# Gate projections of two blocks computed inside their attentions, with silu made from a hyperbolic tangent

**Profile.** How to read it: one execution, slowest core, us unless ns; L and a number is a source line. 1 busy time by engine, 2 the same in 40 slices (tenths; PEclk the granted TensorE clock), 3 DMA queues, 4 the chain that set the end, 5 groups by cost and what they waited for, 6 DMA issues and landing times. The chain is left out here.

```text
span 3192.7 us, 35648 instructions
## 1 busy us (share of the span) xinstructions
PE 2924.4 (92%) x14270; PEld 2282.5 (71%) x14270; DVE 1034.9 (32%) x1727; ACT 1019.8 (32%) x1439; POOL 1162.7 (36%) x379
## 2 busy tenths in 40 slices
PE   8999999999989988889999899877899789999998
PEld 6887788886688767668878587344787436678876
DVE  2110216997334431431110300555300635431101
ACT  3331222234444223233321322244122444143312
POOL 4443443444363346144444442100344011444442
PEclk9999999999999999999999899877999889999999
DMA  4222231243100233122222124000223001122221
GB/s 153 104 92 92 79 119 66 100 144 125 67 1 28 106 119 119 40 79 92 92 95 103 42 103 160 33 3 1 83 102 125 1 24 40 66 92 92 98 87 66
DMA packets 40847, 258.01 MB, mean 81 GB/s; under 512 B 4128, under 2 KB 5536, under 8 KB 13088
## 3 DMA queue, kind: packets, MB, share of 16 engines
q1 hardware_dynamic: 37136, 248.09, 21.9%
q10 hardware_dynamic: 3600, 8.39, 0.7%
HBM read 243.88 MB, written 12.58 MB: 80 GB/s over the span
## 5 line engine op out<-in xcount | busy, mean ns | idle before, releaser
L207 POOL TENSOR_TENSOR weights_lo<-weights_raw,weights_hi 128x2048 fp32r<-128x2048 f32 x201 | 940.8, 4681 | 1567.5 <-ACT weights_hi L198 1567.5
L228 PE MATMUL psum<-x_hi,weights_hi 128*128 128x512 f32 (+1 forms) x2560 | 1009.3, 394 | 100.3 <-DVE x_lo L331 54.5
L229 PE MATMUL psum<-x_lo,weights_hi 128*128 128x512 f32 (+1 forms) x2560 | 1003.0, 392 | 0.0
L230 PE MATMUL psum<-x_hi,weights_lo 128*128 128x512 f32 (+1 forms) x2560 | 1002.2, 391 | 0.0
L198 ACT ACTIVATE weights_hi<-weights_raw 128x2048 fp32r<-128x2048 f32 x202 | 386.6, 1914 | 833.3 <-PE psum L230 725.8
L228 PEld LDWEIGHTS psum<-x_hi,weights_hi 128*128 128x128 f32 x2560 | 489.3, 191 | 217.8 <-issue 84.9
L230 PEld LDWEIGHTS psum<-x_hi,weights_lo 128*128 128x128 f32 x2560 | 489.1, 191 | 100.9
L229 PEld LDWEIGHTS psum<-x_lo,weights_hi 128*128 128x128 f32 x2560 | 489.8, 191 | 98.9
L377 DVE SCALAR_TENSOR_TENSOR arena<-arena,psum 128x512 f32<-128x512 f32 x66 | 45.4, 688 | 554.8 <-PE psum L230 554.8
L228 PE MATMUL psum<-h_hi,weights_hi 128*128 (+1 forms) x528 | 207.7, 393 | 7.7 <-PEq L342 7.7
L229 PE MATMUL psum<-h_lo,weights_hi 128*128 (+1 forms) x528 | 207.2, 392 | 0.0
(11 more groups left out here) (258 smaller groups left out, 3068.1 us busy)
## 6 DMA issues: line engine op xcount, KB each, us to landing
weights_raw<-in_stream SPq DMA_DIRECT2D x202, 1024.0 KB, 4.8
keep_gates<-arena ACTq DMA_DIRECT2D x24, 256.0 KB, 2.0
arena<-keep_gates SPq DMA_DIRECT2D x3, 2048.0 KB, 9.6
arena<-in_na_bias SPq DMA_DIRECT2D x1, 3584.0 KB, 12.9
arena<-in_x_t SPq DMA_DIRECT2D x2, 1024.0 KB, 8.0
keep_x<-arena ACTq DMA_DIRECT2D x1, 2048.0 KB, 8.5
keep_yc<-arena SPq DMA_DIRECT2D x1, 2048.0 KB, 7.0
arena<-keep_yc SPq DMA_DIRECT2D x1, 2048.0 KB, 14.0
```

Source lines behind the costliest of these rows:

```text
L207: K.nc.gpsimd.tensor_tensor(K.wlo[:, 1 - slot, :, :], K.raw[:, 1 - slot, :, :], K.whi[:, 1 - slot, :, :].bitcast(F32), ALU.subtract).then_ ...
L228: K.nc.tensor.matmul(out, whi, xhi, start=start, stop=False)
L229: K.nc.tensor.matmul(out, whi, xlo, start=False, stop=False)
L230: return K.nc.tensor.matmul(out, wlo, xhi, start=False, stop=stop)
```

**Starting point.**

| | before |
|---|---|
| median of three runs | 3190.18 us (3188.05 to 3190.51) |
| profiled execution, its own time | 3194.44 us |
| its span | 3192.7 us |
| mean granted TensorE clock | 0.954 |
| TensorE matmul busy | 2924.4 us (92%) |
| VectorE / ScalarE / GpSimd busy | 1034.9 / 1019.8 / 1162.7 us |
| weight tiles loaded | 202 of 1024 KB, 4.8 us to landing |

**Reference program.**

```python
# block 2: every part is a column range of one projection
h = rms_norm_2(x, norm_w)
rq, rk, rv, rg, nq, ng, ck, cv, sk, sv, wk, wv, gl = jnp.split(h @ w_in, SPLIT_POINTS, axis=-1)
o_ret = rms_norm_2(retention(heads(rq), heads(rk), heads(rv)), ret_norm_w)
y_ret = o_ret * jax.nn.silu(rg)
o_nsa = gates[0] * o_cmp + gates[1] * o_slc + gates[2] * o_win      # gates = sigmoid(gl + b_gate)
y_nsa = o_nsa * jax.nn.silu(ng)
x = x + jnp.concatenate([y_ret, y_nsa], axis=-1) @ w_out

# block 3
q_na, k_na, v_na, q_lat, kv_lat, k_rope, g_a, g_b = jnp.split(x @ w_in, offs, axis=-1)
y_a = neighbourhood_attention_2d(q_na, k_na, v_na, rpb) @ w_branch_na
y_b = latent_attention(q_lat, kv_lat, k_rope, ...) @ w_branch_mla
merged = sigmoid(g_a + b_a) * y_a + sigmoid(g_b + b_b) * y_b
m = merged @ w_out
```

**Patch.** Four tiles of `in_2` (the gates rg and ng) and eight of `in_3` (g_a and g_b) leave their projections and are computed in the attentions `nsa` and `na`: each half tile (one bank, 24 matmuls) in two pieces of 12, which stand between the attention's own matmuls at the slots listed. Bank 7 takes them, so the attention's own output has one bank in place of two. ScalarE evacuates each half, and only then makes the next tile's high part. For block 2, silu(z) is made as (tanh(z/2) + 1) z/2, with VectorE doing the last step; for block 3 the sigmoids move to the merge. As the split x has to stay until then in the memory that was scratch, scratch moves to the arena, and x itself is stored to HBM at the start of each projection and read back in an attention.

```diff
+class FillTiles:
+    BANK = 7
+    STEPS = 2
...
+    def products(self, pe, x, part):
+        K, s = self.K, self.K.s
+        for piece, slot in enumerate(self.slots):
+            if slot != (x, part):
+                continue
+            f, step = piece // self.STEPS, piece % self.STEPS
+            g, j = self.first + f // 2, f % 2
+            if step == 0:
+                if j == 0:
+                    pe.wait_ge(s("lo_ready").sem, g + 1)
+                if f >= 1:
+                    pe.wait_ge(s("fill_taken").sem, s("fill_taken").at(f))
+            for k in range(KC // self.STEPS * step, KC // self.STEPS * (step + 1)):
+                last = three_products(K, K.ps[:, self.BANK, :], K.whi[:, g % 2, 8 * j + k, :], K.wlo[:, g % 2, 8 * j + k, :],
+                                      K.xhi[:, k, :], K.xlo[:, k, :], k == 0, k == KC - 1)
+            if step == self.STEPS - 1:
+                last.then_inc(s(("first_done", "tile_done")[j]).sem, 1)
+
+    def take(self, act, x):
+        K, s = self.K, self.K.s
+        for f in range(self.halves):
+            if self.taken_at[f] != x:
+                continue
+            g = self.first + f // 2
+            wait_bank(K, act, g, f % 2)
+            self.take_half(act, f, K.ps[:, self.BANK, :]).then_inc(s("fill_taken").sem, s("fill_taken").n())
+            if f % 2 == 0:
+                split_hi(K, act, g + 1, (g + 1) // 2 + 1, (g + 1) % 2, 1)
+
+    def gate(self, dve, x):
...
+                dve.wait_ge(s("fill_taken").sem, s("fill_taken").at(f + 1))
+                self.gate_half(dve, f)
...
-def phase_attention_pairs(K, label, pairs, p_unit, pt_unit, load=None):
+def phase_attention_pairs(K, label, pairs, p_unit, pt_unit, load=None, fill=None, x_back=False):
...
+    OUTS = 1 if fill else 2
...
-                if c >= 2 and i == 0 and b == 0:
-                    pe.wait_ge(s("att_out").sem, s("att_out").at(c - 1))
+                if c >= OUTS and i == 0 and b == 0:
+                    pe.wait_ge(s("att_out").sem, s("att_out").at(c - OUTS + 1))
...
             scores(0)
             scores(1)
+            if fill:
+                fill.products(pe, -1, 2)
             for x in range(n):
                 turn(x)
+                if fill:
+                    fill.products(pe, x, 0)
                 if x + 2 < n:
                     scores(x + 2)
+                if fill:
+                    fill.products(pe, x, 1)
                 if x >= 1:
                     product(x - 1)
+                if fill:
+                    fill.products(pe, x, 2)
             product(n - 1)
...
-                if c >= 0 and x == ends[c] + 2:
+                if c >= 0 and x == ends[c] + OUTS:
                     evacuate(c)
+                if fill:
+                    fill.gate(dve, x)
...
                 copy(x)
                 if x + 2 < n:
                     exponential(x + 2)
+                if fill:
+                    fill.take(act, x)
...
+    def take_gate(act, f, bank):
...
+        nc.scalar.activation(A[:, 52 + f % 2, :], bank, ACT.Tanh, scale=0.5)
+        return nc.scalar.activation(A[:, units[f], :], bank, ACT.Copy, scale=0.5)
+
+    def make_silu(dve, f):
+        z = A[:, units[f], :]
+        nc.vector.scalar_tensor_tensor(z, A[:, 52 + f % 2, :], 1.0, z, ALU.add, ALU.mult).then_inc(
+            s("fill_gated").sem, s("fill_gated").n())
...
+    slots = [((11 * p) // 4, 2) for p in range(16)]
+    phase_attention_pairs(K, "nsa", pairs, (A, 16), (A, [48, 50]), load,
+                          fill=FillTiles(K, "gates_2", slots, take_gate, make_silu), x_back=True)
...
+    def act(act, t, g, slot):
+        for c in range(24 + 4 * t, 28 + 4 * t):
+            nc.scalar.activation(A[:, c, :], A[:, c, :], ACT.Sigmoid).then_inc(s("gate_ready").sem, s("gate_ready").n())
...
-    def load_bias(sp):
+
+    def spill_x(sp):
         sp.dma_start(A[:, 40:54, :], K.dram["na_bias"]).then_inc(s("na_bias_in").sem, 16)
+        sp.dma_start(K.dram["keep_x"], A[:, 0:8, :]).then_inc(s("spilled").sem, s("spilled").n(16))
...
-    phase_stream(K, "in_3", names, pe=pe, act=act, presplit=0, load_next=load_bias)
+    phase_stream(K, "in_3", names, pe=pe, act=act, presplit=0, load=spill_x, load_next=wait_loads)
...
+    def take_gate(act, c, bank):
+        return nc.scalar.activation(A[:, 24 + c, :], bank, ACT.Identity, bias=K.vec("b_gate_3", c))
+    slots = [(-1, 2), (-1, 2)] + [(x, part) for x in range(15) for part in range(2)]
+    phase_attention_pairs(K, "na", pairs, (A, 0), (A, [6, 54]), fill=FillTiles(K, "gates_3", slots, take_gate))
```

More of the change, by code:

```diff
@@ L50 @@
     ("ffn2_in", 22), ("ffn2_out", 11),
-    ("rqk_2", 4), ("rv_2", 2), ("mid_2", 8), ("v_2", 1), ("out_2", 4),
-    ("qk_3", 4), ("v_3", 2), ("rest_3", 10), ("branches_3", 4), ("out_3", 4),
+    ("rqk_2", 4), ("rv_2", 2), ("mid_2", 4), ("v_2", 1), ("gates_2", 4), ("out_2", 4),
+    ("qk_3", 4), ("v_3", 2), ("rest_3", 2), ("gates_3", 8), ("branches_3", 4), ("out_3", 4),
     ("ffn3_in", 22), ("ffn3_out", 11),
@@ L1624, with __init__, load, lows @@
 PMAX, PSUMS, PRSUM = 728, 736, 744
-def phase_attention_pairs(K, label, pairs, p_unit, pt_unit, load=None):
+class FillTiles:
+    BANK = 7
+    STEPS = 2
+    def __init__(self, K, name, slots, take_half, gate_half=None, gate_after=2):
+        self.K, self.name, self.take_half, self.gate_half = K, name, take_half, gate_half
+        self.first, self.halves = FIRST_TILE[name], 2 * TILES[name]
+        self.slots = slots
+        assert len(slots) == self.STEPS * self.halves
+        self.taken_at = {f: slots[self.STEPS * f + self.STEPS - 1][0] for f in range(self.halves)}
+        self.gated_at = {f: x + gate_after for f, x in self.taken_at.items()}
+    def load(self, sp):
+        stream_load(self.K, sp, self.name)
+    def lows(self, pool):
+        stream_split_lo(self.K, pool, self.name)
+    def products(self, pe, x, part):
[26 more added lines that the diff above has]
+    def gate(self, dve, x):
+        s = self.K.s
+        for f in range(self.halves):
+            if self.gate_half and self.gated_at[f] == x:
+                dve.wait_ge(s("fill_taken").sem, s("fill_taken").at(f + 1))
+                self.gate_half(dve, f)
@@ L1654, in turned @@
     def turned(x):
-        at = pt_unit[1] + 2 * (x % 2)
+        at = pt_unit[1][x % 2]
         return pt_unit[0][:, at:at + 2, :]
@@ L1659, in scores_bank @@
         return 2 * (x % 2)
+    OUTS = 1 if fill else 2
     def out_bank(c):
-        return 6 + c % 2
+        return 6 + c % OUTS
     def cols(at, x):
@@ L1671, in _ @@
                 load(sp)
+            if x_back:
+                sp.dma_start(A[:, 0:8, :], K.dram["keep_x"]).then_inc(s("x_back").sem, s("x_back").n(16))
+            if fill:
+                fill.load(sp)
+            if x_back:
+                sp.wait_ge(s("x_back").sem, s("x_back").at(16))
+        @block.gpsimd
+        def _(pool):
+            if fill:
+                fill.lows(pool)
         @block.tensor
@@ L1793, in _ @@
             exponential(1)
+            if fill:
+                fill.take(act, -1)
             for x in range(n):
@@ L1880, in phase_mla_norms, with phase_rope @@
     K.end_block()
-def phase_rope(K, label, chunks, matrix, cos, sin, load=None, rows=P, copies=None):
+def phase_rope(K, label, chunks, matrix, cos, sin, scratch, load=None, rows=P, copies=None):
     nc, s = K.nc, K.s
-    A, W = K.A, K.pair
+    A, W = K.A, scratch
     def wait_added(eng, x):
@@ L1910, in _ @@
                     wait_added(pool, x - 2)
-                nc.gpsimd.tensor_tensor(W[:rows, 12 + x % 2, :], A[:rows, c, :], cos, ALU.mult).then_inc(
+                nc.gpsimd.tensor_tensor(W[:rows, x % 2, :], A[:rows, c, :], cos, ALU.mult).then_inc(
                     s("rope_cos").sem, s("rope_cos").n())
@@ L1920, in _ @@
                 dve.wait_ge(s("rope_turned").sem, s("rope_turned").at(x + 1))
-                nc.vector.tensor_tensor(W[:rows, 14 + x % 2, :], K.ps[:rows, x % 2, :], sin, ALU.mult).then_inc(
+                nc.vector.tensor_tensor(W[:rows, 2 + x % 2, :], K.ps[:rows, x % 2, :], sin, ALU.mult).then_inc(
                     s("rope_sin").sem, s("rope_sin").n())
@@ L1924, in _ @@
                 dve.wait_ge(s("rope_cos").sem, s("rope_cos").at(x + 1))
-                nc.vector.tensor_tensor(A[:rows, c, :], W[:rows, 12 + x % 2, :], W[:rows, 14 + x % 2, :], ALU.add).then_inc(
+                nc.vector.tensor_tensor(A[:rows, c, :], W[:rows, x % 2, :], W[:rows, 2 + x % 2, :], ALU.add).then_inc(
                     s("rope_added").sem, s("rope_added").n())
@@ L1994, in pe @@
         stream_pe(K, pe, "mid_2", t0=6)
-        stream_pe_tokens(K, pe, "v_2", t0=14)
+        stream_pe_tokens(K, pe, "v_2", t0=10)
         for i in range(NT):
@@ L2005, in act @@
             bank = K.ps[:, 2 * slot + j, :]
-            func, scale = ACT.Copy, 1.0
+            scale = 1.0
             if t in (4, 5):
@@ L2009, in act @@
```

(96 more changed lines are left out.)

**Effect.** Run time went down by 1.1%.

| | before | after |
|---|---|---|
| median of four runs | 3189.11 us (3186.1 to 3190.51) | 3153.31 us (3150.58 to 3156.14) |
| ratio after to before | | 0.9885, 95% interval 0.9871 to 0.9898 |
| span of the profiled execution | 3192.7 us | 3148.8 us |
| mean granted TensorE clock | 0.954 | 0.962 |
| VectorE / ScalarE / GpSimd busy | 1034.9 / 1019.8 / 1162.7 us | 1055.1 / 1028.2 / 1163.1 us |

The change takes 36 us off (1.15%); the prediction was 3140 us, 3116 to 3164. The two profiled executions lie 43.9 us apart, more than the medians, since before's (3194.44 us) was slower than all four of its timed runs and after's (3150.58 us) was the fastest of its four.

A forecast was written before the change was run, and what follows sets the result against it. TensorE was taken to bound the projections and to alternate with other engines in the attentions' chains. The terms −130 + 62 + 15 + 3 summed to −50 us, giving 3140 us, range 3116 to 3164.

The forecast's parts named there:

- what leaves the projections: In the two projections, bound by TensorE: four and eight weight tiles of 10.8 us leave, 43 + 86, about 130 us less.
- the second attention: In the second attention: pieces in nearly every item make TensorE the limit, 19.6 us of waits go, stage grows about 62 us.
- the first attention's term: In the first attention: pieces in about every third item fill some 25 of 43 us; stage grows by about 15 us.
- ScalarE beside TensorE: In the attentions: ScalarE, about half idle, does its takes and high parts beside TensorE's next work; no separate size given.
- Small terms: Bias table's load and spill of x at the projection, counted 0; sigmoids on ScalarE before the merge, +3 us.
- The bias load and the spill of x: At the projection: the load moved ahead and the spill can hold up the third tile; counted as 0 us.
- The sigmoids: Before the merge: sigmoids on ScalarE add 3 us.

**Why the prediction was right in its sum and wrong in the first attention.**

**The main cause of the gain.** Twelve weight tiles left projections that TensorE bounds (its idle time there was the same before and after, none in one and 9.9 us in the other), which took 130.2 us off. The second attention, with eight of the tiles, took back only 56.6 of its projection's 87.2 us, a gain of 30.6 us: TensorE's idle time there fell from 24.3 to 1.0 us and the granted clock rose from 0.86 to 1.00. The first attention, with the other four, took back 37.6 of 43.0 us. With the third block's half of the change alone the kernel took 3158.22 us, 0.9891 of before (0.9874 to 0.9908), against 0.9885 with both halves: the second block's half is worth nothing that these runs resolve.

**Right: what leaves the projections.** A tile was priced at 48 matmuls of 0.225 us, 10.8 us, and twelve at 130 us. Measured: 43.0 + 87.2 = 130.2 us.

**Right: the second attention.** Forecast: TensorE becomes the limit, the stage grows by about 62 us. Measured: 56.6 us, with 1.0 us of idle time left. The rest is two sizes. The waits to be filled were put at 19.6 us from a window shorter than the stage; over the whole stage they were 24.3 us. The clock gave back more than the 4 us put down for it: TensorE's own time grew by 79.9 us (61.2 to 141.1) for 86.4 us of matmuls (8 x 10.8), 6.5 us less.

**Wrong: the first attention's term.** The prediction said that a piece (12 matmuls put in at one place) fills the waits of about two transposes, so that 25 of 43 us are filled, and that with 3 us from the clock the stage grows by 15 us. It grew by 37.6 us. The fill is the part that failed: TensorE's idle time went from 44.3 to 43.5 us, so 0.8 us were filled; TensorE's own time grew by 38.4 us for 43.2 us of matmuls, so the clock's part was 4.8 us. The term is off by 22.6 us. Two things stand in place of the fill:

- *GpSimd's low parts stop VectorE.* A low part is what rounding leaves of a weight tile, made by GpSimd in one instruction of 4.5 us. The stage had none before; now each of four held up VectorE's multiplication of two columns by the gate, 0.16 us long, for 3.2 to 3.6 us, and TensorE's transposes stand behind that. With the low parts left out, and nothing else (the gates then come from wrong low parts), the multiplications were as short as before, the stage fell from 197.5 to 183.8 us and the kernel to 3139.89 us, 0.9842 of before. The Trainium skill, "SBUF — State Buffer", section "Who interferes with whom", says that a VectorE instruction with two inputs in SBUF and a GpSimd instruction that reads SBUF exclude each other, and that a VectorE reduction never contends with GpSimd on this chip. The trace agrees: the multiplication has both inputs in SBUF and ended with the low part each time, while in the second attention an addition with one operand in PSUM (1.23 us) and a reduction (1.22 us) began under a low part of 4.58 us and kept their usual length:

```profile
2389.07 1.23 DVE L1803 TENSOR_TENSOR psum<-psum,arena 128x1024 f32<-128x1024 f32 x1 [3.92 <-PE psum L1751]
2390.34 1.22 DVE L1805 TENSOR_REDUCE small<-psum 128x2 f32<-128x1024 f32 x1
...
2386.75 4.58 POOL L207 TENSOR_TENSOR weights_lo<-weights_raw,weights_hi 128x2048 fp32r<-128x2048 f32 x1 [14.96 <-ACT weights_hi L198]
```

- *The pieces were longer than the waits.* One of 12 matmuls takes 2.7 us (12 x 0.225), in a stage with 0.9 us of idle time per item (44.3 us over 48), and it stands ahead of the next transposes and scores: VectorE's waits for scores went from 10.4 to 28.1 us. With 6 matmuls at 32 places they were 13.0 us, the stage took 181.1 us and the kernel 3136.15 us, 0.9818 of before. With that and no low parts the stage took 166.7 us in a single run, 6.8 us more than before the change: TensorE's idle time was then 24.2 us, so that 20.1 us were filled, near the 25 that were forecast. The fill that the prediction counted on exists, but not with these pieces and these low parts. Of the 16.4 us that halving gave, 10.2 us were TensorE's idle time and 6.2 us its own time, at a granted clock of 0.91 for 0.84; how much of the idle time was held-back scores and how much ScalarE's copies was not told apart.

**Wrong: ScalarE beside TensorE.** Its takes (the evacuations of a finished half tile) and its high parts (the rounded weights) were to ride along. TensorE waited 9.9 us for ScalarE's copies of the turned probabilities: five waits, each for a copy that stood behind a take, and in four of them behind a high part of 1.91 us as well. In the first attention a take is also two instructions of 0.6 us, where the prediction counted one. Moving the takes one item later did not cure the waits (18.2 us of them), yet it shortened the stage by 13.5 us, as VectorE's stalls then fell under a piece and the granted clock rose to 0.88. With the low parts left out as well it gave no more (187.3 us in a single run), which is why the stalls, and not the copies, are taken for the reason.

**Small terms.** The bias load and the spill of x at the head of the projection held up nothing: that stretch lost 87.2 us for eight tiles of 10.8. The sigmoids, put at 3 us, cost nothing (the merge and the output projection took 102.6 us before, 102.0 after). The products of the latent attention's inputs ran in 24.6 us for 27.5, at a clock of 1.00 for 0.89; that was not forecast.

**The sum.** 3140 us was forecast and 3153.31 measured. The first attention alone would have missed by 22.6 us; the second attention (5.4 us) and the small terms (3.6 and 2.9 us), better than forecast, gave about half of that back. That the misses lay on opposite sides was luck: nothing in the prediction ties them to each other.

**What to carry to other kernels.**

Work taken from a saturated stage into a latency-bound one is worth the idle time it covers there, so compare the length of a piece with the length of one wait, not the totals. Ask of each helper that moves along (here a low part on GpSimd) which engine on the destination's chain it can stop: four low parts cost 13.7 us in the first attention, while eight of them left VectorE's instructions at their old lengths in the second, where the additions and reductions that ran beside them read PSUM. And where an edit helps, look at which wait shrank before believing the reason for it.

**What the runs showed of the hardware.**

- An instruction of 161 ns on two columns took 3.18 to 3.55 us, four times, when both its inputs were in SBUF and GpSimd was at work on 128x2048 elements. Additions with one operand in PSUM were not held: in the second attention their mean was 1232 ns with eight low parts in the stage and 1227 ns before.
- Filling a latency-bound attention raised the granted clock, for the attention's own fp32 matmuls too: 0.86 to 1.00 in the second; 0.77 to 0.84 in the first, where the mean of its transposes of 128x128 went from 338 to 312 ns; and 0.93 there with halved pieces and no low parts.
